# FFN down products of two rounds in one accumulation, high parts on ScalarE

## The chip, the cores and the metric

The kernel runs on the eight NeuronCores of one Trainium2 chip. Each core computes 128 rows of the output (its own tokens), and for that it computes the first block for all 1024 token slots (zeros stand ahead of the sequence, so that its own tokens come last); no core waits for another. The time is the device time in microseconds of the slowest core, from one launch of all eight. Of the engines, TensorE does the matmuls into PSUM, VectorE and ScalarE read PSUM, GpSimd (POOL) prepares weights, and SyncE (SP) issues the weight loads.

## The reference

Two transformer blocks on one sequence of 1024 tokens with a model width of 1024, all in float32. The first block has a token mixer (a gated causal convolution and an RWKV-7 recurrence) and then the channel mixer, which is what the change touches:

```python
def _channel_mixer(hn, w_up, ffn_conv_w, ffn_conv_b, w_down):
    f = jnp.einsum('btd,df->btf', hn, w_up)            # 1024 -> 2 * 2816
    f = _causal_dwconv(f, ffn_conv_w) + ffn_conv_b     # three taps along the tokens
    gate, up = jnp.split(f, 2, axis=-1)
    return jnp.einsum('btf,fd->btd', jax.nn.gelu(gate) * up, w_down)

h = h + _rms_norm(mix, post_mix_g)
ffn = _channel_mixer(_rms_norm(h, pre_ffn_g), w_up, ffn_conv_w, ffn_conv_b, w_down)
h = h + _rms_norm(ffn, post_ffn_g)
```

The second block has a sliding window attention, a forgetting attention, their gated mix, an MLP of width 4096 with squared ReLU, and a gated embedding. Its projections of all tokens follow the FFN directly (`in2` in the kernel).

## The kernel before

Activations lie as 8 tiles of 128 channels x 1024 tokens. Weights come in units of 128x1024 float32 (512 KB), 120 of them in one order: `w_raw[s] <- weights[n]`, with slot s = n % 2. To keep float32 accuracy with the faster matmul type, every operand is split into a high part (its rounding to float32r) and a low part (the rest), and every product is three matmuls: high x high, high x low, low x high. GpSimd does that for the weights (`split`, line 565): line 563 makes `w_hi` by a multiplication with ones, line 572 makes `w_lo` by a subtraction and raises `w_ready`. It may do so for unit n when the load has landed and unit n - 2, which used the same slot, is used up (`w_used` >= n - 1, raised by TensorE's last matmul of each unit). SP loads unit n when `w_ready` says that unit n - 2 is split.

The FFN has 22 rounds; round p takes 128 gate channels and 128 up channels. There are three units to a round: the gate tile (into `ps[0]`), the up tile (`ps[1]`) and the down unit, 8 blocks of 128x128 of `w_down`, one for each output tile. `ps` is the whole PSUM, four tiles of 128x1024. TensorE's order is: up units of round p (`up1`), then the down unit of round p - 1 (`down1`). A gate or up unit is 8 x 3 x 2 = 48 matmuls of 512 columns into one tile; the down unit has 8 output tiles of 6 matmuls, swinging between `ps[2]` and `ps[3]`, so that output tile m waits until VectorE has added tile m - 2 to `o1` in SBUF. All of them are recorded as line 601.

VectorE's order in round p (`round1`, line 1619): take the gate tile out of PSUM with the norm's factor (line 1634), three steps of the convolution (line 1624, then line 1628 twice, for `cg`); take the up tile out (line 1638); the eight additions of the down unit of round p - 1 (line 1645 in round 1, line 1647 after it); three steps of the convolution of the up part (`cu`, which is the tile `sq`); the product with gelu(`cg`) (line 1652); the low part of it (`f_lo`, line 1292). ScalarE does gelu (line 2236) and the high part `f_hi` (line 2238). `f_hi` and `f_lo` hold two rounds.

At the end, round 21 has its up units, then down 20 as ever, and then the last down unit by halves of 512 tokens (lines 1021 and 1664), so that the norm of the first half can begin while the second is computed: ScalarE squares each half tile (line 2194), TensorE sums the squares over the channels with a matmul of ones (`half_sum`, line 940), and VectorE and ScalarE go on to the residual, the next norm and its high and low parts (`half_residuals`, `half_norms`). At the FFN's start the same halves stand (`first_units`, line 979, which runs the first two units by halves with sums of squares in between); ScalarE ends that with the root of the whole norm, a logarithm and an exponential (lines 2201 and 2203).

The order of the work on every engine is written out by hand; engines meet in semaphores. `Steps` counts the steps of a stage on its semaphore: `d_f.at(p, "lo")` is the value after the step "lo" of round p.

## Time and profile before

| | |
|---|---|
| median of 3 runs | 1827.34 us (1826.88 to 1829.67) |
| the profiled execution | 1830.93 us |
| its span, slowest core (core 2) | 1829.1 us |
| spans of the cores | 1811.1 to 1829.1 us |
| TensorE busy | 1718.0 us, 94% |
| VectorE busy | 1199.0 us, 66% |
| GpSimd busy | 624.8 us, 34% |
| ScalarE busy | 463.2 us, 25% |
| instructions | 24679 |

The profile is of one execution, on its slowest core. Busy time is the sum of an engine's instruction times; of two neighbouring matmuls the end of one overlaps the start of the next, so the spacing of starts tells TensorE's rate. PE is TensorE, PEld its weight loads, DVE VectorE, ACT ScalarE, POOL GpSimd. PEclk, the granted clock, is the share of full speed that TensorE was given in a stretch. `L601` is line 601 of the kernel; "<-" behind an idle time names what ended it.

### The profile page before, as it was taken

The page shows a single profiled execution, that of the slowest core. Times are in us where ns is not written, and L with a number is a line of the kernel's source. Part 1 is how long each engine was busy: PE and PEld are TensorE (multiplying, and loading weights), DVE is VectorE, ACT ScalarE, POOL GpSimd, SP SyncE. Part 2 cuts the span into 40 slices and gives each one's busy share as a digit, 9 for nine tenths or more (in the row PEclk, how much of TensorE's full clock was granted, in tenths as well). Part 3 has the DMA queues.
Part 4 walks back from the last instruction along what each step waited for, and adds up shares of the span by engine and source line. Part 5 has one row for each costly group of instructions (what it writes and reads, how often), then busy time and mean ns, then how long its engine had stood idle before and what let it go on. Part 6 is the DMA issues. An engine that isn't in the chain of part 4 may idle for free.

```text
span 1829.1 us, 24679 instructions; the slowest of 8 cores (1811.1 to 1829.1 us)
## 1 busy us (share of the span) xinstructions
PE 1718.0 (94%) x10670; PEld 1309.3 (72%) x10670; DVE 1199.0 (66%) x1180; ACT 463.2 (25%) x629; POOL 624.8 (34%) x246
## 2 busy tenths in 40 slices
PE   5999999859987899999999999999997899999998
PEld 4777777757765657887877878878775478665784
DVE  5466689823344587878878878788787653233783
ACT  4444310023354252000000000000001650043773
POOL 2543444323323524444444444444443145000000
PEclk9999999979999999999999999999998999999887
DMA  5123253281235411111111111111111012483991
GB/s 165 46 87 98 87 156 82 78 223 66 95 95 173 168 35 47 47 46 47 47 46 47 49 55 46 47 46 47 46 47 46 12 38 78 157 303 128 338 322 53
DMA packets 77595, 175.62 MB, mean 96 GB/s; under 512 B 26408, under 2 KB 32936, under 8 KB 77488
## 3 DMA queue, kind: packets, MB, share of 16 engines
q1 hardware_dynamic: 43312, 137.44, 23.3%
q10 hardware_dynamic: 34176, 36.61, 6.5%
q8 instruction: 84, 1.38, 0.3%
q14 instruction: 23, 0.19, 0.0%
HBM read 154.07 MB, written 19.92 MB: 95 GB/s over the span
## 4 chain that ended last, share of the span: by engine, by line
PE 80%; DVE 10%; ACT 3%; DMA 2%; issue 2%; ACTq 1%; POOL 1%; SPq 0%; DVEq 0%; POOLq 0%
PE ps L601 47%; PE ps L1208 5%; PE ps L1037 4%; PE ps L1070 3%; PE ps L810 3%; PE ps L716 2%; DVE blk_x L1461 2%; PE ps L1084 2%; DVE blk_t L1458 2%; PE ps L953 2%; PE ps L940 2%; PE ps L993 2%; PE ps L623 1%; PE ps L749 1%; PE ps L1123 1%
## 5 line engine op out<-in xcount | busy, mean ns | idle before, releaser
L563 POOL TENSOR_TENSOR w_hi<-w_raw,cst 128x1024 fp32r<-128x1024 f32 x120 | 301.2, 2510 | 881.6 <-PE ps L601 569.0
L601 PE MATMUL ps<-u_hi,w_hi 128*128 128x512 f32 x1072 | 338.4, 397 | 28.9 <-DVE u_lo L1293 21.3
L601 PE MATMUL ps<-u_lo,w_hi 128*128 128x512 f32 x1072 | 332.3, 391 | 0.0
L601 PE MATMUL ps<-u_hi,w_lo 128*128 128x512 f32 x1072 | 331.9, 391 | 0.0
L572 POOL TENSOR_TENSOR w_lo<-w_raw,w_hi 128x1024 fp32r<-128x1024 f32 x120 | 314.5, 2621 | 9.4
L601 PEld LDWEIGHTS ps<-u_hi,w_hi 128*128 128x128 f32 x1072 | 201.5, 189 | 79.2 <-issue 22.4
L601 PEld LDWEIGHTS ps<-u_hi,w_lo 128*128 128x128 f32 x1072 | 202.5, 189 | 42.7
L601 PEld LDWEIGHTS ps<-u_lo,w_hi 128*128 128x128 f32 x1072 | 202.4, 189 | 42.6
L1647 DVE TENSOR_TENSOR o<-o,ps 128x1024 f32<-128x1024 f32 x160 | 195.4, 1221 | 37.8 <-PE ps L601 30.7
L2238 ACT ACTIVATE f_hi<-sq 128x1024 fp32r<-128x1024 f32 x22 | 23.3, 1061 | 476.1 <-DVE sq L1652 476.1
L601 PE MATMUL ps<-f_hi,w_hi 128*128 128x512 f32 x336 | 111.6, 413 | 0.0
L601 PE MATMUL ps<-f_lo,w_hi 128*128 128x512 f32 x336 | 104.5, 392 | 0.0
L601 PE MATMUL ps<-f_hi,w_lo 128*128 128x512 f32 x336 | 104.3, 392 | 0.0
L1628 DVE SCALAR_TENSOR_TENSOR sq<-fpu,par,sq 128x1024 f32<-128x1024 f32 x44 | 98.8, 2246 | 1.6
L1628 DVE SCALAR_TENSOR_TENSOR cg<-fpg,par,cg 128x1024 f32<-128x1024 f32 x44 | 98.8, 2245 | 1.6
L1292 DVE TENSOR_TENSOR own_lo<-ring,own_hi 128x1024 fp32r<-128x1024 f32 x64 | 75.7, 1221 | 21.9 <-ACT own_hi L2335 21.3
L601 PEld LDWEIGHTS ps<-f_hi,w_hi 128*128 128x128 f32 x336 | 54.3, 188 | 35.8 <-DVE o L1647 26.9
L601 PEld LDWEIGHTS ps<-f_lo,w_hi 128*128 128x128 f32 x336 | 63.1, 188 | 14.4
L601 PEld LDWEIGHTS ps<-f_hi,w_lo 128*128 128x128 f32 x336 | 63.1, 188 | 14.3
L2236 ACT ACTIVATE cg<-cg 128x1024 f32<-128x1024 f32 x22 | 23.3, 1061 | 191.2 <-DVE cg L1628 191.2
L2335 ACT ACTIVATE own_hi<-ring 128x1024 fp32r<-128x1024 f32 x64 | 65.8, 1055 | 19.9 <-PE ps L1208 19.9
L1638 DVE TENSOR_TENSOR fpu<-ps,rs 128x1024 f32<-128x1024 f32 x22 | 27.0, 1225 | 60.2 <-PE ps L601 60.2
(353 smaller groups left out, 2810.1 us busy)
## 6 DMA issues: line engine op xcount, KB each, us to landing
w_raw<-weights SPq DMA_DIRECT2D x120, 512.0 KB, 3.5
ring<-own_weights SPq DMA_DIRECT2D x114, 512.0 KB, 8.9
x<-xT SPq DMA_DIRECT2D x8, 512.0 KB, 12.7
o_scr<-o_st ACTq DMA_DIRECT2D x16, 256.0 KB, 2.4
o<-o_scr ACTq DMA_DIRECT2D x2, 2048.0 KB, 20.0
h<-xT ACTq DMA_DIRECT2D x8, 512.0 KB, 9.6
bon_scr<-q ACTq DMA_DIRECT2D x4, 512.0 KB, 2.6
kap_scr<-k_st ACTq DMA_DIRECT2D x4, 512.0 KB, 3.4
```

What stands on the lines that cost most here:

```text
L563: return nc.gpsimd.tensor_tensor(dst, src, ones, ALU.mult)
L572: nc.gpsimd.tensor_tensor(w_lo[s][:], w_raw[s][:], w_hi[s][:].bitcast(F32), ALU.subtract).then_inc(w_ready, 1)
L601: ins = mm(acc[:, c], w[s][:, k, :], x[:, c], start=start and j == 0, stop=stop and j == 2)
L716: ins = mm(dst[half_of(hh ^ across), j, :], a(r, j), b(r, j), start=t == 0, stop=t == len(terms) - 1)
L810: ins = mm(ps[1][:, HT:], w[n % 2][:, NP * (j % 2) + k, :], x[b][:, k, :], start=k + q == 0, stop=k == NP - 1 and q == 2)
L1037: ins = mm(ps[j % 2][:, c], w[n % 2][:, k, :], x[:, k, c], start=k == 0 and q == 0, stop=k == KT - 1 and q == 2)
L1070: ins = mm(acc[:, c], lhs, ring[n % RING][:, c], start=start, stop=stop)
L1208: ins = mm(acc[:, c], x[:, k, :], w[:, c], start=first and k + j == 0, stop=last and k == KT - 1 and j == 2)
L1292: return V.tensor_tensor(dst, src, hi.bitcast(F32), ALU.subtract)
L1628: V.scalar_tensor_tensor(out=dst[:], in0=src[:, q:T + q], scalar=par[:, bass.ds(tile_ + fc + 2 * NF1 * q, 1)], in1=dst[:], op0=ALU.mult, o ...
L1647: V.tensor_tensor(o1[:, m, :], o1[:, m, :], ps[2 + m % 2][:], ALU.add).then_inc(*d_fa.inc(f"add{m}"))
L2335: A(own_hi[n % HB][:], ring[n % RING][:], ACT.Copy).then_inc(*a_wh.inc("hi"))
```

## The change

Seven things are changed. (1) The unit order: the down blocks of rounds 2i and 2i + 1 lie in two units that follow the up units of round 2i + 2; each unit has four output tiles with both rounds' blocks. `up_unit(p)` is the number of round p's first unit. (2) TensorE's `joint_down` runs 12 matmuls into an output tile, over both rounds, before VectorE adds it. There are ten joints, for rounds 0 to 19; odd rounds have no down unit behind their up units. (3) VectorE's additions (`down_sum`) stand in even rounds behind each step of the second convolution, behind the product, and four of them behind the low part. (4) Rounds 20 and 21 are taken out of `joint_down`: after the last up units, the first four output tiles of round 20 are computed into all four PSUM tiles, and then by halves round 21's part is added to the same accumulation, the other four output tiles having both rounds in turn; round 21's product, high and low parts are done by halves. (5) The sums of squares at the FFN's end go to `ps[1]` and `ps[2]` and wait for all additions of the first half. (6) `w_hi` of the FFN's units from the third on (64 of 66) is made by ScalarE, in the order of `weight_high` calls, and GpSimd waits for it and makes only `w_lo`. (7) `f_hi` and `f_lo` hold three rounds (`FB`), `cg` moves to the tile `sums`, and `h` and three tiles behind it move by 64 bytes.

```diff
+FB = 3
+
+
+def up_unit(p):
+
+    return 2 * p if p < 2 else 6 * (p // 2) - 2 + 4 * (p % 2)
...
+
+ACT_HIGHS = range(U_FFN1 + 2, U_IN2)
...
-        f_hi = at("f_hi", [P, 2, T], A4, F32R)
-        f_lo = at("f_lo", [P, 2, T], A4 + 8, F32R)
-        fpg = at("fpg", [P, T + 2], A4 + 16)
-        fpu = at("fpu", [P, T + 2], A4 + 20.03125)
-        cg = at("cg", [P, T], A4 + 24.0625)
-        cu = sq
+        f_hi = at("f_hi", [P, FB, T], A4, F32R)
+        f_lo = at("f_lo", [P, FB, T], A4 + 12, F32R)
+        fpg = at("fpg", [P, T + 2], A4 + 24)
+        fpu = at("fpu", [P, T + 2], A4 + 28.03125)
+        cg, cu = sums, sq
...
+        LAST_TILES = (ps[2], ps[3], ps[0], ps[1])
...
                     pool.wait_ge(w_used, n - 1)
-                copy(w_hi[s][:], w_raw[s][:]).then_inc(*l_hi.inc("hi"))
-                pool.wait_ge(l_hi.sem, n + 1)
+                if n in ACT_HIGHS:
+                    pool.wait_ge(a_wh.sem, n - ACT_HIGHS[0] + 1)
+                else:
+                    copy(w_hi[s][:], w_raw[s][:]).then_inc(*l_hi.inc("hi"))
+                    pool.wait_ge(l_hi.sem, l_hi.emitted)
                 nc.gpsimd.tensor_tensor(w_lo[s][:], w_raw[s][:], w_hi[s][:].bitcast(F32), ALU.subtract).then_inc(w_ready, 1)
 
...
                 if m == 0:
-                    pe.wait_ge(*(a_gl.at(2 * NP - 1, "ln"), (half_var, b + 1), d_f.at(NF1 - 1, "evu"), d_f_last.at(KT * b + KT - 1, "add"))[q])
-                mm(ps[1 if q == 2 else 3][:, HALVES[b]], ptile("ones"), half_tile[m % 4], start=m == 0, stop=m == KT - 1).then_inc(half_added, 1)
+                    pe.wait_ge(*(a_gl.at(2 * NP - 1, "ln"), (half_var, b + 1), d_f_last.at(KT - 1, "add"), d_f_last.at(KT * b + KT - 1, "add"))[q])
+                mm(ps[1 + b][:, 0:HT] if q == 2 else ps[3][:, HALVES[b]], ptile("ones"), half_tile[m % 4], start=m == 0, stop=m == KT - 1).then_inc(half_added, 1)
 
             for b in range(2):
 
...
 
-            def down1(p, n, s, b):
-
-                parts = [(ps[2 + m % 2], f_hi[:, b, :], f_lo[:, b, :], True, True,
-                          [d_f.at(p, "lo")] * (m == 0) + ([d_fa.at(p, f"add{m - 2}")] if m > 1 else [d_fa.at(p - 1, f"add{m + 6}")] if p else []))
-                         for m in range(KT)]
-                for m, ins in unit(n, s, parts):
-                    if m < KT - 1:
-                        ins.then_inc(dn1, 1)
-                ins.then_inc(w_used, 1)
+            def joint_down(i, n):
+
+                for m in range(KT):
+                    u, g = n + m // 4, m % 4
+                    if g == 0:
+                        pe.wait_ge(w_ready, u + 1)
+                    if m == 0:
+                        pe.wait_ge(*d_f.at(2 * i + 1, "lo"))
+                    if m > 1 or i:
+                        pe.wait_ge(*(d_fa.at(i, f"add{m - 2}") if m > 1 else d_fa.at(i - 1, f"add{m + 6}")))
+                    for t in range(2):
+                        b = (2 * i + t) % FB
+                        for q, (w, x) in enumerate(((w_hi, f_hi), (w_hi, f_lo), (w_lo, f_hi))):
+                            for c in HALVES:
+                                ins = mm(ps[2 + m % 2][:, c], w[u % 2][:, 4 * t + g, :], x[:, b, c], start=t + q == 0, stop=t == 1 and q == 2)
+                    ins.then_inc(w_used if g == 3 else dn1, 1)
 
             def first_units(n0, q, xh, xl, st_lo):
...
             first_units(U_FFN1, 1, u2_hi, u2_lo, d_h1l)
-            n0 = U_FFN1 + 2
-            for i in range(0, (NF1 - 2) // 2):
-                for t in range(2):
-                    p = 2 * i + t + 1
-                    up1(p, n0 + 6 * i + 3 * t, (n0 + 3 * t) % 2)
-                    down1(p - 1, n0 + 6 * i + 3 * t + 2, (n0 + 3 * t) % 2, t)
-            n1 = n0 + 3 * (NF1 - 2)
-            up1(NF1 - 1, n1, n1 % 2)
-            down1(NF1 - 2, n1 + 2, n1 % 2, (NF1 - 2) % 2)
-
-
-            n = n1 + 3
-            pe.wait_ge(w_ready, n + 1)
-            pe.wait_ge(*d_f.at(NF1 - 1, "lo"))
+            for p in range(1, NF1):
+                n = U_FFN1 + up_unit(p)
+                up1(p, n, n % 2)
+                if p % 2 == 0:
+                    joint_down(p // 2 - 1, n + 2)
+            n1 = U_FFN1 + up_unit(NF1 - 1)
+
+            def last_down(p, m, b):
+
+                last = p == NF1 - 1
+                n = n1 + 2 + last
+                for q, (w, x) in enumerate(((w_hi, f_hi), (w_hi, f_lo), (w_lo, f_hi))):
+                    ins = mm(LAST_TILES[m % 4][:, HALVES[b]], w[n % 2][:, m, :], x[:, p % FB, HALVES[b]], start=not last and q == 0,
+                             stop=last and q == 2)
+                return ins
+
+            pe.wait_ge(w_ready, n1 + 3)
+            pe.wait_ge(*d_f.at(NF1 - 2, "lo"))
+            for m in range(4):
+                pe.wait_ge(*(d_fa.at(NF1 // 2 - 2, f"add{m + 6}") if m < 2 else d_f.at(NF1 - 1, ("evg", "evu")[m - 2])))
+                for b in range(2):
+                    last_down(NF1 - 2, m, b)
+            pe.wait_ge(w_ready, n1 + 4)
             for b in range(2):
+                pe.wait_ge(*d_fl.at(0, f"lo{b}"))
                 for m in range(KT):
-                    if m < 2:
-                        pe.wait_ge(*d_fa.at(NF1 - 2, f"add{m + 6}"))
-                    else:
-                        pe.wait_ge(*d_f_last.at(KT * b + m - 2, "add"))
-                    for q, (w, x) in enumerate(((w_hi, f_hi), (w_hi, f_lo), (w_lo, f_hi))):
-                        ins = mm(ps[2 + m % 2][:, HALVES[b]], w[n % 2][:, m, :], x[:, 1, HALVES[b]], start=q == 0, stop=q == 2)
-                    ins.then_inc(w_used if b and m == KT - 1 else dn_last, 1)
+                    if m > 3:
+                        pe.wait_ge(*d_f_last.at(KT * b + m - 4, "add"))
+                        ins = last_down(NF1 - 2, m, b)
+                        if b and m == KT - 1:
+                            ins.then_inc(w_used, 1)
+                    last_down(NF1 - 1, m, b).then_inc(w_used if b and m == KT - 1 else dn1, 1)
                     if b:
                         half_sum(2, 0, m)
...
 
-            def round1(p, n, t, first=False):
+            def round1(p, first=False, last=False):
+
+                n, t = U_FFN1 + up_unit(p), p % FB
 
                 def conv(dst, src, j, names):
                     fc = PAR["ffn_conv_w"]
                     tile_ = p + NF1 * j
                     V.tensor_scalar(dst[:], src[:, 2:], par[:, bass.ds(tile_ + fc + 4 * NF1, 1)],
                                     par[:, bass.ds(tile_ + PAR["ffn_conv_b"], 1)], ALU.mult, ALU.add).then_inc(*d_f.inc(names[0]))
+                    if j:
+                        down_sum(0)
                     for q in (1, 0):
                         dve.wait_ge(*d_f.at(p, names[1 - q]))
                         V.scalar_tensor_tensor(out=dst[:], in0=src[:, q:T + q], scalar=par[:, bass.ds(tile_ + fc + 2 * NF1 * q, 1)],
                                                in1=dst[:], op0=ALU.mult, op1=ALU.add).then_inc(*d_f.inc(names[2 - q]))
+                        if j:
+                            down_sum(2 - q)
+
+                def down_sum(m):
+
+                    if p == 0 or p % 2:
+                        return
+                    i = p // 2 - 1
+                    dve.wait_ge(*((w_used, n + 3 + m // 4) if m % 4 == 3 else (dn1, 6 * i + 3 * (m // 4) + m % 4 + 1)))
+                    if i == 0:
+                        V.tensor_copy(o1[:, m, :], ps[2 + m % 2][:]).then_inc(*d_fa.inc(f"add{m}"))
+                    else:
+                        V.tensor_tensor(o1[:, m, :], o1[:, m, :], ps[2 + m % 2][:], ALU.add).then_inc(*d_fa.inc(f"add{m}"))
 
                 dve.wait_ge(w_used, n + 1)
                 if not first:
...
                 V.tensor_tensor(fpu[:, 2:], ps[1][:], rs[:], ALU.mult).then_inc(*d_f.inc("evu"))
-                for m in () if first else range(KT):
-                    if m < KT - 1:
-                        dve.wait_ge(dn1, 7 * (p - 1) + m + 1)
-                    else:
-                        dve.wait_ge(w_used, n + 3)
-                    if p == 1:
-                        V.tensor_copy(o1[:, m, :], ps[2 + m % 2][:]).then_inc(*d_fa.inc(f"add{m}"))
-                    else:
-                        V.tensor_tensor(o1[:, m, :], o1[:, m, :], ps[2 + m % 2][:], ALU.add).then_inc(*d_fa.inc(f"add{m}"))
                 dve.wait_ge(*d_f.at(p, "evu"))
                 conv(cu, fpu, 1, ("cu1", "cu2", "cu3"))
                 dve.wait_ge(*d_f.at(p, "cu3"))
                 dve.wait_ge(*a_f.at(p, "gelu"))
+                if last:
+                    for b, c in enumerate(HALVES):
+                        V.tensor_tensor(cu[:, c], cu[:, c], cg[:, c], ALU.mult).then_inc(*d_fl.inc(f"prod{b}"))
+                    for b, c in enumerate(HALVES):
+                        dve.wait_ge(*a_fl.at(0, f"hi{b}"))
+                        lo_of(f_lo[:, t, c], cu[:, c], f_hi[:, t, c]).then_inc(*d_fl.inc(f"lo{b}"))
+                    return
                 V.tensor_tensor(cu[:], cu[:], cg[:], ALU.mult).then_inc(*d_f.inc("prod"))
+                down_sum(3)
                 dve.wait_ge(*a_f.at(p, "hi"))
                 lo_of(f_lo[:, t, :], cu[:], f_hi[:, t, :]).then_inc(*d_f.inc("lo"))
-
-            round1(0, U_FFN1, 0, first=True)
-            for i in range(0, (NF1 - 2) // 2):
-                for t in range(2):
-                    round1(2 * i + t + 1, U_FFN1 + 2 + 6 * i + 3 * t, (t + 1) % 2)
-            round1(NF1 - 1, U_FFN1 + 2 + 3 * (NF1 - 2), 1)
-            dve.wait_ge(*d_f.at(NF1 - 1, "lo"))
+                for m in range(4, KT):
+                    down_sum(m)
+
+            for p in range(NF1):
+                round1(p, first=p == 0, last=p == NF1 - 1)
             def last_sum(b, m):
-                dve.wait_ge(*((w_used, U_IN2) if b and m == KT - 1 else (dn_last, KT * b + m + 1)))
-                V.tensor_tensor(o1[:, m, HALVES[b]], o1[:, m, HALVES[b]], ps[2 + m % 2][:, HALVES[b]], ALU.add).then_inc(*d_f_last.inc("add"))
+                dve.wait_ge(*((w_used, U_IN2) if b and m == KT - 1 else (dn1, JOINT + KT * b + m + 1)))
+                V.tensor_tensor(o1[:, m, HALVES[b]], o1[:, m, HALVES[b]], LAST_TILES[m % 4][:, HALVES[b]], ALU.add).then_inc(*d_f_last.inc("add"))
 
             for m in range(KT):
                 last_sum(0, m)
-            half_residuals(2, last_sum, "post_ffn_g", "g_mix", d_h2, d_h2l, a_h2, u3_hi, u3_lo, [U_IN2 - 1, U_IN2 - 1])
+            half_residuals(2, last_sum, "post_ffn_g", "g_mix", d_h2, d_h2l, a_h2, u3_hi, u3_lo, [U_IN2 - 2, U_IN2 - 2])
             dve.wait_ge(half_rs, 6)
 
...
+            def weight_high(n):
+
+                act.wait_ge(w_landed[n % 2], 16 * (n // 2) + 16)
+                act.wait_ge(w_used, n - 1)
+                A(w_hi[n % 2][:], w_raw[n % 2][:], ACT.Copy).then_inc(*a_wh.inc("hi"))
 
             def round1(p, t):
+                n = U_FFN1 + up_unit(p)
+                weight_high(n + 2)
                 act.wait_ge(*d_f.at(p, "cg3"))
                 A(cg[:], cg[:], ACT.Gelu_apprx_tanh).then_inc(*a_f.inc("gelu"))
+                weight_high(n + 3)
+                if p == NF1 - 1:
+                    for b, c in enumerate(HALVES):
+                        act.wait_ge(*d_fl.at(0, f"prod{b}"))
+                        A(f_hi[:, t, c], cu[:, c], ACT.Copy).then_inc(*a_fl.inc(f"hi{b}"))
+                    return
                 act.wait_ge(*d_f.at(p, "prod"))
                 A(f_hi[:, t, :], cu[:], ACT.Copy).then_inc(*a_f.inc("hi"))
-
-            for i in range(0, NF1 // 2):
-                for t in range(2):
-                    round1(2 * i + t, t)
-            half_norms(2, ps[1], d_h2, a_h2, u3_hi, "g_mix")
+                if p and p % 2 == 0:
+                    for m in (4, 5):
+                        weight_high(n + m)
+
+            for p in range(NF1):
+                round1(p, p % FB)
+            half_norms(2, (ps[1][:, 0:HT], ps[2][:, 0:HT]), d_h2, a_h2, u3_hi, "g_mix")
...
         tile(w_up, FF1 + p * P)
-        if p:
-            rows([block(w_down, p - 1, m) for m in range(KT)])
-    rows([block(w_down, NF1 - 1, m) for m in range(KT)])
+        if p and p % 2 == 0:
+            for g in range(0, KT, 4):
+                rows([block(w_down, p - 2 + t, g + m) for t in range(2) for m in range(4)])
+    for p in (NF1 - 2, NF1 - 1):
+        rows([block(w_down, p, m) for m in range(KT)])
     w2 = a["w_in_2"][0]
     off = dict(zip(("qa", "ka", "va", "qb", "kb", "vb", "f", "g"), IN2_AT))
     for unit_ in IN2_ORDER:
```

## Rows read from the trace of the kernel before

**Rows 1.** The cores: span, mean granted clock of each.

```profile
core 1: 1811.1 us, clock 0.980
...
core 2: 1829.1 us, clock 0.968
```

**Rows 2.** The chain of waits by engine and by line (page, part 4).

```profile
PE 80%; DVE 10%; ACT 3%; DMA 2%; issue 2%; ACTq 1%; POOL 1%; SPq 0%; DVEq 0%; POOLq 0%
...
PE ps L601 47%; PE ps L1208 5%; PE ps L1037 4%; PE ps L1070 3%; PE ps L810 3%; PE ps L716 2%; DVE blk_x L1461 2%; PE ps L1084 2%; DVE blk_t L1458 2%; PE ps L953 2%; PE ps L940 2%; PE ps L993 2%; PE ps L623 1%; PE ps L749 1%; PE ps L1123 1%
```

**Rows 3.** Three stretches, core 2: us, PE, PEld, DVE, ACT, POOL busy, PEclk, DMA share, GB/s.

```profile
735.00:1380.00 645.00, 645.00 (x2781) 513.84 (x2780) 523.59 (x348) 41.37 (x39) 294.11 (x117) 1.00 0.15 48
...
1412.50:1416.00 3.50, 3.46 (x9) 2.61 (x9) 1.22 (x2) 0.63 (x1) 0.00 (x0) 0.54 0.00 0
...
1740.00:1790.00 50.00, 50.00 (x197) 40.85 (x196) 40.57 (x36) 35.08 (x34) 0.00 (x0) 0.81 0.97 316
```

**Rows 4.** Timeline of TensorE: start, us, instruction; an idle time ahead stands in brackets.

```profile
1021.66 0.62 PE L601 MATMUL ps<-f_hi,w_hi 128*128 128x512 f32 x2
...
1033.35 0.61 PE L601 MATMUL ps<-u_hi,w_hi 128*128 128x512 f32 x2
...
1055.11 0.61 PE L601 MATMUL ps<-f_hi,w_hi 128*128 128x512 f32 x2
```

**Rows 5.** Waits of the weight loads: us in total, times, longest.

```profile
PEld ps L601 <- DVE o L1647: 26.9, 91, 0.4
```

**Rows 6.** Groups of instructions: busy us, mean ns, idle before (page, part 5).

```profile
L1647 DVE TENSOR_TENSOR o<-o,ps 128x1024 f32<-128x1024 f32 x160 | 195.4, 1221 | 37.8 <-PE ps L601 30.7
...
L2238 ACT ACTIVATE f_hi<-sq 128x1024 fp32r<-128x1024 f32 x22 | 23.3, 1061 | 476.1 <-DVE sq L1652 476.1
```

**Rows 7.** Timeline of VectorE in rounds 1, 10 and 21.

```profile
721.03 1.23 DVE L1638 TENSOR_TENSOR fpu<-ps,rs 128x1024 f32<-128x1024 f32 x1 [0.81 <-PE ps L601]
...
1021.86 1.23 DVE L1638 TENSOR_TENSOR fpu<-ps,rs 128x1024 f32<-128x1024 f32 x1 [2.96 <-PE ps L601]
...
1034.69 1.93 DVE L1624 TENSOR_SCALAR sq<-fpu,par 128x1024 f32<-128x1024 f32 x1
...
1036.65 4.62 DVE L1628 SCALAR_TENSOR_TENSOR sq<-fpu,par,sq 128x1024 f32<-128x1024 f32 x2
...
1389.57 1.23 DVE L1638 TENSOR_TENSOR fpu<-ps,rs 128x1024 f32<-128x1024 f32 x1 [2.96 <-PE ps L601]
```

**Rows 8.** Timeline of TensorE and VectorE at the FFN's end.

```profile
1389.37 0.62 PE L601 MATMUL ps<-f_hi,w_hi 128*128 128x512 f32 x2
...
1412.54 0.77 PE L1021 MATMUL ps<-f_hi,w_hi 128*128 128x512 f32 x1 [11.35 <-DVE f_lo L1292]
...
1414.26 0.69 DVE L1664 TENSOR_TENSOR o<-o,ps 128x512 f32<-128x512 f32 x1 [1.83 <-PE ps L1021]
...
1421.21 1.02 PE L940 MATMUL ps<-sq,cst 128*128 128x512 f32 x2
...
1432.10 1.02 PE L940 MATMUL ps<-sums,cst 128*128 128x512 f32 x2
...
1444.68 0.79 PE L993 MATMUL ps<-u_hi,w_hi 128*128 128x512 f32 x1
```

**Rows 9.** Timeline of GpSimd in round 10.

```profile
1033.66 2.40 POOL L563 TENSOR_TENSOR w_hi<-w_raw,cst 128x1024 fp32r<-128x1024 f32 x1 [6.79 <-PE ps L601]
```

**Rows 10.** Timeline of VectorE in round 0.

```profile
706.71 0.81 DVE L1624 TENSOR_SCALAR sq<-fpu,par 128x1024 f32<-128x1024 f32 x1
...
707.56 2.61 DVE L1628 SCALAR_TENSOR_TENSOR sq<-fpu,par,sq 128x1024 f32<-128x1024 f32 x2
```

**Rows 11.** Timeline of ScalarE and TensorE at the FFN's start.

```profile
693.52 1.28 ACT L2203 ACT_TABLE_LOAD   x1
...
694.81 1.06 ACT L2203 ACTIVATE rs<-rs 128x1024 f32<-128x1024 f32 x1
...
698.92 0.72 PE L601 MATMUL ps<-u_hi,w_hi 128*128 128x512 f32 x2 [1.12 <-DVE fpg L1634]
```

25 lines of the change are left out of this document (14 added, 11 removed).

## The prediction

> **What bounds the kernel now.** I read the cores first: core 2 is the slowest, 1829.1 us at a mean granted clock of 0.968, while core 1 needs 1811.1 us at 0.980 [rows 1]. All times below are of core 2. The chain that ended last is TensorE's for 80%, and 47% of the span is line 601, the matmuls that the units go through [rows 2]. The FFN is 690 us of this: from 735 to 1380 us TensorE is never idle by the page's count, at a granted clock of 1.00 (its 2.4 GHz level), while VectorE is busy for 524 us, ScalarE for 41 and GpSimd for 294 [rows 3]. So the limit looks like TensorE alone; the spacing says otherwise. One up pair runs from 1033.35 to 1055.11 us: 96 matmuls in 21.76 us, 0.2267 us each [rows 4]. The down unit before it has 48 matmuls and should take 10.88 us, but it runs from 1021.66 to 1033.35, 11.69 us [rows 4]. What it waits for is VectorE's additions: TensorE's weight loads sat idle for them 91 times, 26.9 us in all (not all of that is lost, as the load runs ahead) [rows 5]. Per tile of the down product VectorE needs 1.22 us for the addition [rows 6] plus the signal each way, TensorE 6 x 0.2267 = 1.36 us, with two PSUM tiles to swing between: VectorE is slightly the slower.
>
> The loss from all rounds: the evacuation of the up tile (L1638) starts at 721.03 us in round 1 and at 1389.57 in round 21 [rows 7]. That is 20 periods of 33.43 us, where 144 matmuls are 32.64 us. So 0.79 us per round, 15.7 us in all.
>
> At the end of the FFN there is a second hole. After down 20 TensorE waits 11.35 us for round 21's convolution, product and low part, which stand behind eight additions on VectorE; the last down starts at 1412.54 [rows 8].
>
> **The change, part by part.**
>
> *Joint down products.* Matmuls are neither added nor removed: 96 per pair of rounds, now 12 to a tile. The full-size additions go from 168 to 80 (8 in each of 21 rounds, now 8 in each of 10 joints; the last 16 half-size ones stay): 88 x 1.22 = 107 us less on VectorE, worth nothing by itself, as VectorE has slack. What counts is that a tile now takes 12 x 0.2267 = 2.72 us and its addition still 1.22. But the additions now stand behind convolution steps, so I place them. T is the start of the joint unit. In the old trace the up tile's evacuation starts 0.20 us after the down unit's first matmul and takes 1.23 [rows 4, 7]. The bias step cu1 starts at T+1.45. GpSimd starts a split 0.3 us after the unit ends [rows 4, 9]; now ScalarE does 1.06 us of it first [rows 6], so GpSimd's low part runs from about T+1.4 to T+3.8. Does cu1 wait for it? In round 0, with GpSimd idle, cu1 took 0.81 us and two convolution steps 2.61 [rows 10]; in the rounds after, with splits beside them, they took 1.93 and 4.62, and cu1 ended 0.56 us past the end of GpSimd's instruction (1033.66 + 2.40) [rows 7, 9]. So cu1 ends at T+2.3 if it starts first, at T+4.4 if GpSimd does. Then add0 ends at T+4.15 (tile 0 is complete at T+2.9) or at T+5.65. Tile 2 would start at T+5.44: stall 0 or 0.35 us. The next ones, in the late case: cu2 to 7.0, add1 to 8.2 (tile 3 could start at 8.5), cu3 to 9.5, add2 to 10.8 (tile 4: 11.2), product to 12.1, add3 to 13.3 (tile 5: 14.0), low part behind ScalarE's high part to 14.6, add4 to 15.9 (tile 6: 16.7), then only additions of 1.22 in steps of 2.72. All in time. I take 0.2 us for each of 10 joints, 2.0 us; the bounds are 0 and 1.57 each, as its two down units stall now. Gain 15.7 - 2.0 = 13.7 us.
>
> The Trainium skill ("SBUF — State Buffer", "SBUF: two separate sides") says that VectorE and GpSimd share a port pair as an exclusive lock, taken by whichever starts first for its whole instruction. The 1.93 against 0.81 us of cu1 agrees. By it the race at T+1.4 is all or nothing, 0 or 3.5 us over ten joints; the traces of before do not show who wins.
>
> *High parts on ScalarE.* 64 copies of 128x1024, 1.06 us each by the row of f_hi [rows 6], on an engine that is idle for most of this stage. ScalarE's order matters, as each copy waits for a unit to be used and queues gelu and hi behind it. Round p, even: copy for joint unit 1 when the gate unit ends; gelu at about 7 us after that; copy for joint unit 2 at T; hi at T+12.1; copy for the next gate unit at T+13.2, low part to T+16.8, needed at T+21.8: 5 us of slack, the smallest of the steady state. The others are ready 4 us after a unit that lasts 10.9 us. In odd rounds the next evacuation waits for this round's low part, ready at T'+10.5 and due at T'+11.1; TensorE needs that buffer only at T'+21.8. SP's loads hang on w_ready as before, one unit ahead. Inside the FFN this costs nothing; cover gone, each microsecond beyond 5 costs ten.
>
> *Start.* The first copy now stands behind the last root on ScalarE, which ends at 694.81 + 1.06 = 695.87 us [rows 11]; then copy to 696.95, low part 2.4 us or a little more (the same size as the copy in [rows 9]), ready at 699.5. TensorE started this unit at 698.92 [rows 11]. Loss 0.65 us. Bounds: 0, and 3.2 if two table loads of 1.28 us had to go around the copy [rows 11]; I take none, since gelus and copies alternate from 735 to 1380 us and 39 instructions of 1.06 us fill all of ScalarE's 41.4 us [rows 3]. The second unit: gelu of round 0 started once its convolution was through, and that was before the evacuation that ended at 706.7 [rows 10], so by 705.5; even from there gelu, copy and low part take 1.06 + 1.06 + 2.6 and end by 710.3, needed at 699.6 + 10.9 = 710.5.
>
> *Last rounds.* Old: from the first matmul of down 20 (1389.37) to the end of the eighth half-sum (1432.10 + 0.87) is 43.6 us [rows 8]. New, from the same point: 4 tiles of round 20, 24 matmuls, 5.4 us; no additions stand in round 21, so evacuation to 1.43, cu1 to 4.4, cu2 and cu3 to 7.0, half a product 0.69 to 7.7, half a high part, an estimated 0.6, to 8.4, half a low part 0.69 to 9.15 (VectorE's halves by the half-size addition [rows 8]). TensorE resumes at 9.2: 3.8 us idle. Then 72 matmuls, 16.3 us, and eight half-sums at 0.87 each (the old steps are (1432.10 - 1421.21)/7 = 1.556 us, of which 0.68 is three matmuls [rows 8]), 7.0 us. The first half-sum now waits for all eight additions of the first half: 0.35 us. End at 32.9. Gain 10.7. After the old hole the granted clock is 0.54 for 3.5 us, nearly all of it at the 1.2 GHz level [rows 3], some 1.6 us lost; after 3.8 us the clock may or may not be down. I keep 10.0, bounds 9.1 and 10.7.
>
> Both last weight buffers are now held to the end of that loop, so the split of the next stage's first unit begins at about 32 and is ready at 38; TensorE asked for it at 1444.68, that is 55.3 - 10.7 = 44.6 in the new count [rows 8]. Covered by 7 us.
>
> **Sum.** 13.7 - 0.65 + 10.0 = 23.1 us. The profiled execution took 1830.93 us (span 1829.1 and 1.8 around it), 3.6 above the median of the runs shown, 1827.34. Taken from the median: 1804.3 us.
>
> **Rivals.**
> *The additions come late.* If GpSimd's low part met the convolution steps that stand between additions, one would take 3.3 us instead of 1.3 (4.62 for the two, 2.61 without [rows 7, 10]); add1 would then end at 10.2 against 8.5, 1.7 us per joint, 17 in all: 1821 us. For it: all of VectorE's order rests on the placement above. Against: GpSimd has one low part per unit now, at T+1.4 and T+14.4, not at T+5. 6%.
> *Slower by the clock.* A stage without gaps could be granted less. From 1740 to 1790 us this core has 0.81 for the whole stretch [rows 3]. At 0.81 the FFN's 690 us would grow by 160, and the time be about 1965; any mean below 1 - 23/690 = 0.967 makes the change a loss. Against: from 735 to 1380 it is 1.00 with matmuls 97.6% dense, and inside an up pair there are 96 of them without a gap. 3%.
> The Trainium skill ("TensorE: Matmul & The Clock Gate", Part 1) has a peak-current limiter that holds a die at 13/16 of the clock when three of its cores run dense matmuls. By that rule the FFN would be at 0.81 already before the change; the 1.00 over 645 us disagrees, the 0.81 near the end looks like it.
> *ScalarE's order holds up the weights.* A unit late by over 5 + 2.3 us per pair would eat the gain. Its in-order waits speak for it, the slack worked out above against. 2%, time 1827 to 1840.
> *Only the end gains*, each joint stalling 1.57 us as its two down units do now: 1827.3 - 10.0 + 0.65 = 1818 us. 6%.
> *The last stage's clock turns out otherwise.* Core 1 is 18 us shorter [rows 1]; the 0.81 of core 2 over 50 us near the end [rows 3] is worth 9.5 of them, and it may last longer; if the slow cores were granted more, 1795 to 1800. It has nothing to do with the change, but a shift of 23 us may touch it. 8%.
> My forecast has 75%, its own range 1801 to 1809. A measurement of this kernel tells about 0.2%, 3.7 us, from no change. Faster 0.94, same 0.02, slower 0.04. Eight in ten: 1798 to 1812.
>
> **What would show it.** Right: pairs of rounds of 65.3 to 65.7 us (twice 33.43 = 66.9 before); weight loads idle for VectorE's additions a few us instead of 27; cu1 at either 0.8 or 2.9 us and the steps at 1.3; one hole of about 4 us before the last down; TensorE at 1.00 in the FFN; 80 full-size additions instead of 168. Wrong: TensorE waiting for w_lo within the FFN, a step of 3.3 us between additions with a wait of TensorE behind it, a granted clock under 1.00 between 735 and 1380 us, or a hole of 8 us or more at the end.

## The result

The changed kernel takes 1808.64 us (median of 4 runs, 1806.19 to 1829.53); the ratio of its runs to those of the kernel before is 0.9883, 95% interval 0.9869 to 0.9898, so 1.2% faster: about 21 us, with 18.6 to 23.9 us in the interval, where 23.1 were forecast. The medians, 1827.34 us before and 1808.64 us now, lie 18.7 us apart. The time lies inside the range and 4.3 us above the forecast. In some executions the cores of one die run at a lower granted clock (here the one of 1829.53 us, cores 0 to 3 at 0.956 to 0.965); the ratios leave such executions out, and so do the times of the experiments below.

The profiled execution took 1808.51 us. Its slowest core is core 6; the cores take 1789.3 to 1806.7 us. Span and mean granted clock of core 2, the slowest before, and of core 6 (answers to [rows 1]):

```profile
core 2: 1803.8 us, clock 0.979
...
core 6: 1806.7 us, clock 0.980
```

No core stands out as core 2 did before. The page's chain by engine and by line (answers to [rows 2]) and its costliest groups (busy us, mean ns, idle before; answer to [rows 6]):

```profile
PE 77%; DVE 11%; DMA 3%; ACT 3%; issue 2%; ACTq 1%; POOL 1%; SPq 0%; DVEq 0%; POOLq 0%
PE ps L619 34%; PE ps L1001 12%; PE ps L1071 4%; PE ps L1242 3%; PE ps L828 3%; PE ps L734 2%; DVE blk_x L1495 2%; DVE blk_t L1492 2%; PE ps L1104 2%; PE ps L1118 2%; PE ps L971 2%; PE ps L958 2%; PE ps L1018 2%; PE ps L641 1%; PE ps L1037 1%
...
L2286 ACT ACTIVATE w_hi<-w_raw 128x1024 fp32r<-128x1024 f32 x64 | 67.7, 1058 | 266.5 <-PE ps L619 176.9
L1680 DVE TENSOR_TENSOR o<-o,ps 128x1024 f32<-128x1024 f32 x72 | 87.5, 1215 | 44.3 <-PE ps L1001 43.7
...
L1001 PEld LDWEIGHTS ps<-f_hi,w_hi 128*128 128x128 f32 x320 | 59.3, 188 | 16.1 <-DVE o L1680 3.9
...
L1660 DVE TENSOR_SCALAR sq<-fpu,par 128x1024 f32<-128x1024 f32 x22 | 63.2, 2872 | 0.8
```

Before, the down products were part of line 601's 47%; now they are line 1001's 12% beside line 619's 34%. The full-size additions are 72 here, and the first joint's 8 are plain copies (L1678), 80 in all as intended; the weight loads' idle time before them is 3.9 us in this group (0.4 more elsewhere), where it was 26.9 in [rows 5]. The last line is the one to follow: the bias step of the up half's convolution (cu1) takes 2.87 us on average, where it took 1.93 before [rows 7] and 0.81 with GpSimd idle [rows 10].

Two stretches of core 6 to set beside those of [rows 3], the second 5 us earlier (us, PE, PEld, DVE, ACT, POOL busy, PEclk, DMA share, GB/s):

```profile
735.00:1380.00 645.00, 644.86 (x2832) 530.64 (x2831) 402.82 (x275) 102.90 (x98) 141.85 (x59) 1.00 0.15 49
...
1735.00:1785.00 50.00, 48.26 (x214) 37.34 (x213) 38.00 (x34) 34.31 (x40) 0.00 (x0) 1.00 0.80 280
```

In the FFN VectorE is busy for 403 us instead of 524, GpSimd for 142 instead of 294, ScalarE for 103 instead of 41. TensorE keeps its 1.00 (the 2.4 GHz level), and in the last stage it has 1.00 where the slowest core before had 0.81.

To see where the time came from I cut every core's trace at three instructions that both kernels have: VectorE's first instruction of the FFN (the multiply that makes rs), the last evacuation of an up tile (round 21), and the next stage's first evacuation. In us, all eight cores unless a range or cores are named:

| stretch | before | after | difference |
|---|---|---|---|
| FFN: rs to the last up tile | 693.8 (693.4 to 694.4) | 681.8 | -12.0 |
| behind it, to the next stage's first evacuation | 93.1 to 93.9 | 86.0 to 86.4 | -7.0 |
| rest, most cores | 336.7 to 338.4 | 334.8 to 338.8 | 0 |
| rest, cores 2 and 3 of before | 346.4, 349.1 | - | |

By these stretches the change itself is worth 19.0 us. The slowest cores of the two profiled executions (2 before, 6 after) differ by 22.4: 11.9 and 6.7 from the first two stretches, 7.7 from the rest (346.4 to 338.8; core 2 had 0.81 there), less 3.9 that core 6 had lost before the FFN began (699.8 against 695.9). In this pair the last stage's clock, which the change does not touch, thus adds to the gain. Whether it also has a part in the 21 us of the ratio is not shown, as the interval holds 19.0 too.

### The profile page after: what moved, and what is told of

It is laid out like the page before. It is cut to its first block, busy times and chain, and to the rows that moved or that the text cites. A ratio compares the mean times of both kernels' runs of the same rounds, so it can differ in the third digit from the quotient of the medians.

```text
span 1806.7 us, 24657 instructions; the slowest of 8 cores (1789.3 to 1806.7 us)
## 1 busy us (share of the span) xinstructions
PE 1693.7 (94%) x10670; PEld 1308.0 (72%) x10670; DVE 1058.4 (59%) x1094; ACT 529.9 (29%) x694; POOL 454.3 (25%) x182
## 3 DMA queue, kind: packets, MB, share of 16 engines
q1 hardware_dynamic: 43312, 137.44, 23.9%
## 4 chain that ended last, share of the span: by engine, by line
PE 77%; DVE 11%; DMA 3%; ACT 3%; issue 2%; ACTq 1%; POOL 1%; SPq 0%; DVEq 0%; POOLq 0%
PE ps L619 34%; PE ps L1001 12%; PE ps L1071 4%; PE ps L1242 3%; PE ps L828 3%; PE ps L734 2%; DVE blk_x L1495 2%; DVE blk_t L1492 2%; PE ps L1104 2%; PE ps L1118 2%; PE ps L971 2%; PE ps L958 2%; PE ps L1018 2%; PE ps L641 1%; PE ps L1037 1%
## 5 line engine op out<-in xcount | busy, mean ns | idle before, releaser
L590 POOL TENSOR_TENSOR w_lo<-w_raw,w_hi 128x1024 fp32r<-128x1024 f32 x120 | 301.3, 2511 | 576.4 <-ACT w_hi L2286 572.0
L578 POOL TENSOR_TENSOR w_hi<-w_raw,cst 128x1024 fp32r<-128x1024 f32 x56 | 143.9, 2570 | 469.7 <-PE ps L619 196.0
L2286 ACT ACTIVATE w_hi<-w_raw 128x1024 fp32r<-128x1024 f32 x64 | 67.7, 1058 | 266.5 <-PE ps L619 176.9
L1680 DVE TENSOR_TENSOR o<-o,ps 128x1024 f32<-128x1024 f32 x72 | 87.5, 1215 | 44.3 <-PE ps L1001 43.7
L1001 PE MATMUL ps<-f_hi,w_hi 128*128 128x512 f32 x320 | 99.8, 393 | 0.1
L1001 PE MATMUL ps<-f_lo,w_hi 128*128 128x512 f32 x320 | 98.7, 390 | 0.0
L1001 PE MATMUL ps<-f_hi,w_lo 128*128 128x512 f32 x320 | 98.6, 389 | 0.0
L1685 DVE TENSOR_TENSOR fpg<-ps,rs 128x1024 f32<-128x1024 f32 x22 | 27.0, 1225 | 100.7 <-PE ps L619 100.5
L1689 DVE TENSOR_TENSOR fpu<-ps,rs 128x1024 f32<-128x1024 f32 x22 | 26.9, 1225 | 83.4 <-PE ps L619 83.4
L1001 PEld LDWEIGHTS ps<-f_hi,w_hi 128*128 128x128 f32 x320 | 59.3, 188 | 16.1 <-DVE o L1680 3.9
L1660 DVE TENSOR_SCALAR sq<-fpu,par 128x1024 f32<-128x1024 f32 x22 | 63.2, 2872 | 0.8
```

Source lines behind the costliest of these rows:

```text
L578: return nc.gpsimd.tensor_tensor(dst, src, ones, ALU.mult)
L590: nc.gpsimd.tensor_tensor(w_lo[s][:], w_raw[s][:], w_hi[s][:].bitcast(F32), ALU.subtract).then_inc(w_ready, 1)
L1001: ins = mm(ps[2 + m % 2][:, c], w[u % 2][:, 4 * t + g, :], x[:, b, c], start=t + q == 0, stop=t == 1 and q == 2)
L1660: V.tensor_scalar(dst[:], src[:, 2:], par[:, bass.ds(tile_ + fc + 4 * NF1, 1)], par[:, bass.ds(tile_ + PAR["ffn_conv_b"], 1)], ALU.mult, A ...
L1680: V.tensor_tensor(o1[:, m, :], o1[:, m, :], ps[2 + m % 2][:], ALU.add).then_inc(*d_fa.inc(f"add{m}"))
L2286: A(w_hi[n % 2][:], w_raw[n % 2][:], ACT.Copy).then_inc(*a_wh.inc("hi"))
```

## Inside a joint

VectorE, GpSimd and the TensorE rows that matter, in the joint of core 6 that starts at T = 1009.46 (start, us, instruction, idle ahead in brackets):

```profile
1009.46 0.62 PE L1001 MATMUL ps<-f_hi,w_hi 128*128 128x512 f32 x2
...
1014.44 0.61 PE L1001 MATMUL ps<-f_hi,w_lo 128*128 128x512 f32 x2
1015.07 0.73 PE L1001 MATMUL ps<-f_hi,w_hi 128*128 128x512 f32 x2
...
1009.65 1.22 DVE L1689 TENSOR_TENSOR fpu<-ps,rs 128x1024 f32<-128x1024 f32 x1 [4.00 <-PE ps L619]
1010.92 2.97 DVE L1660 TENSOR_SCALAR sq<-fpu,par 128x1024 f32<-128x1024 f32 x1
1013.81 1.21 DVE L1680 TENSOR_TENSOR o<-o,ps 128x1024 f32<-128x1024 f32 x1
1014.94 1.27 DVE L1666 SCALAR_TENSOR_TENSOR sq<-fpu,par,sq 128x1024 f32<-128x1024 f32 x1
1016.14 1.21 DVE L1680 TENSOR_TENSOR o<-o,ps 128x1024 f32<-128x1024 f32 x1
...
1010.95 2.39 POOL L590 TENSOR_TENSOR w_lo<-w_raw,w_hi 128x1024 fp32r<-128x1024 f32 x1 [8.48 <-ACT w_hi L2286]
```

Read it from the bottom. GpSimd's low part runs from 1010.95 to 1013.34. cu1 is noted from 1010.92, 0.03 us earlier, and yet ends only at 1013.89, 0.55 behind GpSimd's end: it was held until GpSimd was through. Addition 0 ends at 1015.02 = T+5.56. TensorE's third tile, which would start at 1014.90 (0.45 after 1014.44), starts at 1015.07 and its first pair of matmuls takes 0.73 instead of 0.62: about 0.3 us lost. From there on all is in time. A pair of rounds, from 1009.46 to the next joint's first matmul:

```profile
1075.05 0.62 PE L1001 MATMUL ps<-f_hi,w_hi 128*128 128x512 f32 x2
```

65.59 us, against 288 x 0.2267 = 65.28 without a stall.

Is it the same in every joint? One line's durations, shortest, median and longest:

```profile
L1660 DVE TENSOR_SCALAR sq<-fpu,par x22: 812/2969/2974, 707.6 to 1382.8; 128x1024 f32<-128x1024 f32 x22
```

The shortest is round 0's. The median is the longest to within 0.01 us, and the 63.2 us of the group above are 0.81 and 21 times 2.97. There is no race at this place.

## The FFN's end

TensorE, VectorE and GpSimd of core 6 from the last up tile's evacuation on; T is 1381.36, the first matmul of down 20 (answers to [rows 8]):

```profile
1382.82 2.97 DVE L1660 TENSOR_SCALAR sq<-fpu,par 128x1024 f32<-128x1024 f32 x1
...
1390.70 0.47 PE L1037 MATMUL ps<-f_hi,w_hi 128*128 128x512 f32 x1 [3.73 <-DVE f_lo L1326]
...
1391.93 0.49 PE L1037 MATMUL ps<-f_hi,w_lo 128*128 128x512 f32 x1
1392.22 0.63 PE L1037 MATMUL ps<-f_hi,w_hi 128*128 128x512 f32 x1
1392.64 0.63 PE L1037 MATMUL ps<-f_lo,w_hi 128*128 128x512 f32 x1
...
1401.63 1.10 PE L958 MATMUL ps<-sq,cst 128*128 128x512 f32 x2 [0.19 <-DVE o L1712]
...
1422.15 2.68 POOL L590 TENSOR_TENSOR w_lo<-w_raw,w_hi 128x1024 fp32r<-128x1024 f32 x1
...
1422.66 2.71 DVE L1621 TENSOR_TENSOR h<-h,o 128x512 f32<-128x512 f32 x1
...
1426.67 0.69 DVE L1621 TENSOR_TENSOR h<-h,o 128x512 f32<-128x512 f32 x1
...
1426.75 2.07 PE L958 MATMUL ps<-sums,cst 128*128 128x512 f32 x2 [3.21 <-ACT sums L2242]
...
1430.48 1.42 PE L1018 MATMUL ps<-u_hi,w_hi 128*128 128x512 f32 x1
```

The one hole is 3.73 us and ends at T+9.34 (forecast 3.8 and 9.2). About 1.2 us behind it the matmuls' starts go from 0.23 to 0.43 us apart, TensorE's 1.2 GHz level, and stay so for 3.3 us. The eight half-sums end at T+34.85 where 32.9 was forecast. Then the first addition of the residual (h<-h,o) takes 2.71 us instead of 0.69, with a GpSimd low part of the next stage's second unit beside it (it ends 0.54 us behind that one's end), and the norm's products behind it come late. The next stage's first product starts at T+49.1, 6.2 us earlier than before (T+55.3) instead of 10.7.

So three costs were to be explained: the late addition in each joint, the slow matmuls behind the hole, the long residual. And one gain: is it really VectorE's additions that the joints took off TensorE?

## The experiments

The stretches are those of the table above: **FFN** (693.8 before, 681.8 after) and **behind it** (93.3 and 86.3). Cores agree to about 0.3 us where no range is given, so these resolve far smaller costs than whole runs do.

**1. The high parts alone.** The kernel before, with the FFN units' high parts on ScalarE:

```diff
+ACT_HIGHS = range(U_FFN1 + 2, U_IN2)
...
-                copy(w_hi[s][:], w_raw[s][:]).then_inc(*l_hi.inc("hi"))
-                pool.wait_ge(l_hi.sem, n + 1)
+                if n in ACT_HIGHS:
+                    pool.wait_ge(a_wh.sem, n - ACT_HIGHS[0] + 1)
+                else:
+                    copy(w_hi[s][:], w_raw[s][:]).then_inc(*l_hi.inc("hi"))
+                    pool.wait_ge(l_hi.sem, l_hi.emitted)
```

> The kernel before, with only the high parts of the FFN's units 3 to 66 moved to ScalarE. Theory A (VectorE's additions hold each round, the high parts on ScalarE give nothing): from the first to the last evacuation of the up tile 684 us stays within 1 us, rounds 33.4 us; the FFN's start 0.6 us later, the hole before the last down about 1 us shorter; ratio to before 0.999 to 1.001. Rival B (GpSimd holding VectorE up is what costs, and the moved high parts are half of the gain): rounds at 33.0 us or less, ratio 0.996 or less.

Measured: 1827.10 us, ratio 1.0002 (0.9990 to 1.0013). FFN 694.3 to 695.0, behind it 93.2 to 93.9. The waits of the weight loads of core 0 (us in total, times, longest; answer to [rows 5]), and the durations of cu1 there:

```profile
PEld ps L606 <- DVE o L1652: 27.9, 96, 0.4
...
L1629 DVE TENSOR_SCALAR sq<-fpu,par x22: 806/809/1868, 699.3 to 1398.6; 128x1024 f32<-128x1024 f32 x22
```

The additions hold TensorE as before, although cu1 takes 0.81 us here: its wait for GpSimd is not what costs in the kernel before. The high parts alone bring nothing and cost 0.7 us, about the late start of the first unit. The hole before the last down stays at 11.35 us, where the expectation had it 1 us shorter.

**2. The joints alone.** The changed kernel, with every high part back on GpSimd:

```diff
-ACT_HIGHS = range(U_FFN1 + 2, U_IN2)
+ACT_HIGHS = range(0)
...
             def weight_high(n):
 
+                if n not in ACT_HIGHS:
+                    return
```

> The changed kernel with all high parts back on GpSimd. Theory A: the joint works without ScalarE; GpSimd holds the port for 4.8 instead of 2.4 us, but starts 1.1 us earlier, so the bias step ends at about 3.3 us after the joint's start and the first addition at 4.6, in time for tile 2 at 5.4: pairs of rounds of 65.3 to 65.8 us (65.6 in the changed kernel), start 0.6 us earlier; ratio to before 0.985 to 0.989. Rival B: the high parts on GpSimd push the additions late, pairs of 66.3 us or more, ratio 0.992 or more.

Measured: 1805.00 us, ratio 0.9848 (0.9786 to 0.9910). FFN 677.9, that is 15.9 below before and 3.9 below the changed kernel; behind it 87.0 to 87.8. TensorE waits for no addition at all. The timeline of VectorE and GpSimd in one joint (core 1):

```profile
1009.68 1.80 DVE L1660 TENSOR_SCALAR sq<-fpu,par 128x1024 f32<-128x1024 f32 x1
1011.41 1.21 DVE L1680 TENSOR_TENSOR o<-o,ps 128x1024 f32<-128x1024 f32 x1
1012.54 2.29 DVE L1666 SCALAR_TENSOR_TENSOR sq<-fpu,par,sq 128x1024 f32<-128x1024 f32 x1
...
1008.53 2.41 POOL L578 TENSOR_TENSOR w_hi<-w_raw,cst 128x1024 fp32r<-128x1024 f32 x1 [5.47 <-PE ps L619]
1011.02 2.73 POOL L590 TENSOR_TENSOR w_lo<-w_raw,w_hi 128x1024 fp32r<-128x1024 f32 x1
```

With its own high part first, GpSimd starts 1.2 us earlier, cu1 ends 0.54 behind that instruction (1011.48 and 1010.94), and addition 0 is through at T+4.40 instead of T+5.56 (T is 1008.22 here). The next low part costs the convolution step 1.0 us, where there is slack. The gain comes from the joints; the high parts on ScalarE take 3.9 us of it away in the FFN. At its end they give some of that back: with GpSimd doing both parts of the last units the hole is 4.58 us instead of 3.73, and the stretch behind the FFN 0.7 to 1.5 us longer. TensorE of core 0 at that place:

```profile
1371.17 0.47 PE L1037 MATMUL ps<-f_hi,w_hi 128*128 128x512 f32 x1 [4.58 <-DVE f_lo L1326]
```

**3. Half the addition, no joints.** The kernel before, with a shorter VectorE instruction in place of the joints; it leaves out half of each sum, so only its times count:

```diff
-V.tensor_tensor(o1[:, m, :], o1[:, m, :], ps[2 + m % 2][:], ALU.add).then_inc(*d_fa.inc(f"add{m}"))
+V.tensor_tensor(o1[:, m, 0:HT], o1[:, m, 0:HT], ps[2 + m % 2][:, 0:HT], ALU.add).then_inc(*d_fa.inc(f"add{m}"))
```

> The kernel before, with the FFN's additions of rounds 2 to 21 over the first 512 of 1024 columns only (0.69 instead of 1.22 us each; half of the sums is left out). Theory A: the stall of 0.79 us per round is VectorE's additions, so rounds fall to 32.64 us, first to last evacuation to about 668.5 us (684.3 before), and the hole before the last down falls by some 4 us, as VectorE reaches the convolution earlier; ratio about 0.989 to 0.991. Rival: the stall is TensorE's own, from changing the PSUM tile every six matmuls; then rounds stay at 33.4.

Measured: 1812.38 us, ratio 0.9889 (0.9828 to 0.9951). FFN 678.7, so 15.1 lower; behind it 92.3 to 93.1, only some 0.7 lower. The group of the additions:

```profile
L1647 DVE TENSOR_TENSOR o<-o,ps 128x512 f32<-128x512 f32 x160 | 110.0, 688 | 96.8 <-PE ps L601 94.1
```

0.69 us instead of 1.22, and the stall that the prediction put at 15.7 us is gone without any joint. Behind the FFN the expectation missed: the eight additions of down 20 end when TensorE's eighth tile does, 8 x 1.36 us, however short each addition is. The hole is 11.35 us here too. It is thus made by the order (round 21's steps behind those additions), not by the additions' length.

**4. Additions first.** The changed kernel, with all eight additions of a joint ahead of the up tile's convolution steps, and ScalarE's copy moved ahead of its f high part to keep the order of the waits:

```diff
                 V.tensor_tensor(fpu[:, 2:], ps[1][:], rs[:], ALU.mult).then_inc(*d_f.inc("evu"))
...
+                for m in range(KT):
+                    down_sum(m)
...
-                        if j:
-                            down_sum(2 - q)
```

> The changed kernel with all eight additions of a joint ahead of the second convolution instead of behind its steps, and ScalarE's high parts of the next two units ahead of the activations' high part. Theory A: additions need no fine placing once a tile takes 2.72 us; the first now ends at 4.2 us after the joint's start, no stall, pairs of 65.3 us (65.6 in the changed kernel), some 3 us less in all; ratio 0.985 to 0.988. Rival: the convolution pushed to the end of the joint makes the low part or the next gate tile late and TensorE waits for it, pairs of 66.5 us or more.

Measured: 1803.04 us, ratio 0.9846 (0.9751 to 0.9942). FFN 678.5; behind it 86.3, on two cores 84.7. VectorE in one joint (core 0):

```profile
1010.17 1.22 DVE L1676 TENSOR_TENSOR o<-o,ps 128x1024 f32<-128x1024 f32 x1 [1.50 <-PE ps L1001]
...
1027.63 0.81 DVE L1660 TENSOR_SCALAR sq<-fpu,par 128x1024 f32<-128x1024 f32 x1
```

Each addition follows its tile, 1.50 us idle before each; cu1, in the joints now far from GpSimd, takes 0.81. The additions behind the convolution steps were no gain here: put ahead of them they are 3.3 us better.

**5. cu1 first.** Does the late addition come from cu1's wait for GpSimd? The changed kernel, in which GpSimd's low part beside cu1 waits for it:

```diff
+JOINT_SECONDS = {U_FFN1 + up_unit(p) + 3: p for p in range(2, NF1, 2)}
...
+                if n in JOINT_SECONDS:
+                    pool.wait_ge(*d_f.at(JOINT_SECONDS[n], "cu1"))
```

> The changed kernel, with GpSimd's low part of the second unit of each pair of rounds held back until the second convolution multiply (cu1) of that round is done. Theory A: in the changed kernel cu1 takes 2.97 us since it meets that low part, so the first addition starts late and TensorE loses 0.32 us for each pair member; held back, cu1 takes 0.8 us, the additions are on time, and the FFN goes from 681.8 to about 678.5 us, as in the kernel with the additions first. Rival B: the low part then falls on the next convolution step (cu2) and delays a later addition by as much: the FFN stays at 681.8 us or more, and the convolution step after cu1 shows 2.5 us or more.

Measured: 1802.77 us in one run. FFN 678.5 as expected; behind it 86.3 to 86.4 on five cores, 87.0 and 87.1 on cores 7 and 2, and 84.7 on core 6. One joint of core 5, VectorE and then GpSimd:

```profile
1006.10 0.81 DVE L1663 TENSOR_SCALAR sq<-fpu,par 128x1024 f32<-128x1024 f32 x1
1007.55 1.22 DVE L1683 TENSOR_TENSOR o<-o,ps 128x1024 f32<-128x1024 f32 x1 [0.64 <-PE ps L1004]
1008.69 1.88 DVE L1669 SCALAR_TENSOR_TENSOR sq<-fpu,par,sq 128x1024 f32<-128x1024 f32 x1
...
1007.08 2.40 POOL L593 TENSOR_TENSOR w_lo<-w_raw,w_hi 128x1024 fp32r<-128x1024 f32 x1 [9.45 <-DVE sq L1663]
```

cu1 is back at 0.81. The low part now runs under the addition, which reads PSUM and is not slowed (1.22), and costs the convolution step behind it 0.6 us, which is slack. Rival B falls. With experiment 2 this splits the 3.9 us of the high parts: 3.3 for cu1's wait in the joints (681.8 to 678.5), 0.6 for the late start (678.5 to 677.9).

**6. The late low part.** The changed kernel, in which GpSimd's low part of the next stage's second unit waits for the fifth residual addition. (The 4 in the edit counts from 0; the expectation says the fourth, and it calls the long addition the second, which is the first in the timeline above.)

```diff
+                if n == U_IN2 + 1:
+                    pool.wait_ge(*d_h2.at(4, "res"))
```

> The changed kernel, with GpSimd's low part of the unit after the next stage's first (a 128x1024 subtraction of weights) held back until the fourth residual addition is done. Theory A: the second residual addition of the profiled core took 2.71 us instead of 0.69 because that low part ran beside it; held back, all residual additions take about 0.7 us and the stretch from the last evacuation of the up products to the next stage's first evacuation is 2.0 us shorter (86.3 to about 84.3 us). Rival B: the long residual has another cause, or the low part, now later, is what the second unit's matmuls wait for: the stretch stays at 86.3 us or grows. The FFN before it stays at 681.8 us by both.

Measured: 1804.61 us in one run. FFN 681.8; behind it 84.6 on three cores and 84.7 on two, 85.5 on core 4, and 83.1 and 83.0 on cores 3 and 1. The first and the fifth residual addition of core 0 (the three between them take 0.69 as well) and GpSimd's low part:

```profile
1412.85 0.69 DVE L1623 TENSOR_TENSOR h<-h,o 128x512 f32<-128x512 f32 x1
...
1421.58 0.69 DVE L1623 TENSOR_TENSOR h<-h,o 128x512 f32<-128x512 f32 x1
...
1422.42 2.38 POOL L592 TENSOR_TENSOR w_lo<-w_raw,w_hi 128x1024 fp32r<-128x1024 f32 x1 [10.17 <-DVE h L1623]
```

The residuals are short and the stretch is 1.7 us shorter (2.0 expected). Core 1's further 1.6 us is a hint for the next one. Its TensorE had the same hole of 3.73 us, but its clock did not fall behind it. The 5 us from the restart on, core 0 and then core 1 (columns as in [rows 3]):

```profile
1381.00:1386.00 5.00, 5.00 (x16) 3.92 (x17) 2.90 (x5) 1.70 (x3) 0.00 (x0) 0.66 0.00 0
...
1387.00:1392.00 5.00, 5.00 (x23) 4.09 (x23) 3.71 (x6) 2.54 (x4) 0.00 (x0) 1.00 0.00 0
```

The same hole and the same work: 16 matmuls at a granted clock of 0.66 on core 0, 23 at 1.00 on core 1.

**7. The hole filled.** The changed kernel, with 15 matmuls of 128x512 put into TensorE's idle time; they write half of a product tile that is overwritten afterwards:

```diff
+                    for _ in range(15 if m == 3 and b else 0):
+                        mm(LAST_TILES[3][:, HALVES[1]], w_hi[n1 % 2][:, 3, :], f_hi[:, (NF1 - 2) % FB, HALVES[1]], start=True, stop=True)
                     last_down(NF1 - 2, m, b)
```

> The changed kernel, with 15 matmuls of 128x512 more (they write half of a product tile that is overwritten afterwards, so no value changes) put just before the last group of the last rounds, where TensorE stands idle for 3.73 us until the low part of f is there. Theory A: the granted clock fell to half after that idle time and cost about 1.9 us in the matmuls behind it; with the idle time filled the clock stays at 1.00, the matmuls behind it come every 0.22 us, and the stretch up to the next stage's first evacuation falls from 86.3 to about 84.4 us. Rival B: the half clock has another cause and stays (0 us gained), or the added matmuls run past the moment at which f is ready and cost what they overrun, up to 0.5 us.

Measured: 1805.77 us in one run. FFN 681.8; behind it 84.7 to 84.8 on every core, 1.6 below the changed kernel. TensorE of core 2:

```profile
1390.77 0.47 PE L1037 MATMUL ps<-f_hi,w_hi 128*128 128x512 f32 x1 [0.34 <-DVE f_lo L1328]
...
1392.22 0.39 PE L1037 MATMUL ps<-f_hi,w_hi 128*128 128x512 f32 x1
...
1400.05 1.10 PE L958 MATMUL ps<-sq,cst 128*128 128x512 f32 x2 [0.19 <-DVE o L1714]
```

The restart comes as late as before (the filler does not help f to be ready), but now no matmul behind it is at the low level, and the sum behind the loop starts 9.28 us after the restart instead of 10.93. That is all of the gain. The window from 1391 to 1396 us in the changed kernel and then in this one (columns as in [rows 3]): PEclk 0.66 and 1.00, 16 and 23 matmuls.

```profile
1391.00:1396.00 5.00, 5.00 (x16) 3.98 (x15) 2.90 (x5) 2.09 (x4) 0.00 (x0) 0.66 0.00 0
```
```profile
1391.00:1396.00 5.00, 5.00 (x23) 4.13 (x23) 3.64 (x6) 2.53 (x4) 0.00 (x0) 1.00 0.00 0
```

**8. All three together.** High parts on GpSimd but for the last unit's (the diff), and the edits of experiments 6 and 7:

```diff
-ACT_HIGHS = range(U_FFN1 + 2, U_IN2)
+ACT_HIGHS = range(U_IN2 - 1, U_IN2)
```

> The changed kernel with three edits together: the high parts of the FFN's units back on GpSimd but for the last one, the late low part of the run before last, and the filled idle time. If the three costs found are separate they add up: FFN 681.8 to 677.9 us, the stretch behind it 86.3 to 84.3 by the late low part and to about 82.4 with the clock kept, in all 7.8 us less than the changed kernel, about 1800.7 us, ratio to the kernel before 0.985 (0.984 to 0.986). Rival: the costs are not separate (the next stage's first products then wait for something else, such as the unit's low part or the norm), and the stretch behind the FFN stays above 84 us: 1802.5 us or more.

Measured: 1799.48 us (1797.51 to 1821.10 in 6 runs), ratio to before 0.9874 (0.9832 to 0.9915); the median alone would give 1799.48 / 1827.51 = 0.985, as expected, and the one run at 1821.10 (cores 0 to 3 at a clock of 0.963 to 0.970) raises the ratio and widens the interval. FFN 677.9, behind it 83.0 on every core: 3.9 and 3.3 us below the changed kernel, where 1.65 and 1.7 add up to 3.35 (the expectation had 82.4, from larger shares of both). The three costs are separate.

Then this kernel and the changed one in the same rounds:

> The changed kernel once more, unedited, so that it is timed on the same chip and in the same rounds as the kernel with the three edits. Both theories: 1806 to 1809 us, ratio to the kernel before 0.989; FFN 681.8 us, the stretch behind it 86.3 us.

> The kernel with the three edits once more, in the same rounds as the changed kernel. Theory A: the stages' 7.2 us (3.9 in the FFN, 3.3 behind it) are what the whole kernel gains, so its median stands 7 to 8 us below that of the changed kernel, near 1800 us, ratio to the kernel before about 0.985. Rival B: the last stage, whose length differs by core with the granted clock, gives back part of it, and the gain is below 5 us.

Measured: the changed kernel 1808.36, 1810.38 and 1813.55 us, ratio 0.9900 (0.9823 to 0.9976); the other 1797.70, 1799.66 and 1804.75 us, ratio 0.9838 (0.9777 to 0.9899). The medians are 10.7 us apart, with three runs each and a spread of 5 and 7 us; the stages say 7.2 (681.8 to 677.9 on every core, and 86.3 to 83.0; behind the FFN three cores of the changed kernel are at 84.7, 87.1 and 87.2, by their clock behind the hole). No sign is left that the last stage gave the gain back, but the intervals overlap too much to exclude it.

## Why the prediction came out as it did

**The stall, 15.7 us: right.** Experiment 3 takes 15.1 of it away with a shorter addition and nothing else; experiment 2 takes it away with joints alone (FFN 15.9 lower).

**The new stall, 0.2 us per joint: low.** From TensorE's first matmul of the FFN to the first of down 20 it was 690.45 us (1389.37 - 698.92 in [rows 8, 11]) and is 677.95: 12.5 us gained where 13.7 stood in the sum, so 0.32 per joint. My late case was 0.35 and describes each joint nearly to the step (add0 at T+5.65, found T+5.56), though its two times, 5.65 and 5.44, differ by 0.21 only and the working does not say where the rest comes from. The step that failed is the choice between the two cases. I took a value in between, as for a coin that falls differently each time; it fell ten times the same way. By the Trainium skill ("SBUF — State Buffer", "SBUF: two separate sides") whichever of the two starts first gets the shared ports for its whole instruction. The trace agrees on the whole instruction and not on who gets it, if its start times are taken at their word: cu1 starts 0.03 us ahead and waits some 2.2 us.

**ScalarE's high parts, "costs nothing" inside the FFN: wrong.** They cost 3.3 us there, which is the new stall of the joints once more, and 0.6 at the start, 3.9 in all (experiments 2 and 5); at the FFN's end they give 0.7 to 1.5 back (experiment 2). The working had the fact in it, a GpSimd start at T+1.4 instead of T+0.3, and booked it under the joints as if it were given. With GpSimd doing both parts its first instruction ends at T+2.7 and cu1 soon behind; ScalarE's 1.06 us in front moves the only remaining GpSimd instruction right over cu1, and the 2.4 us saved on GpSimd were of no use in the joints. I looked for a cost in ScalarE's own queue (its 5 us of slack held) and not in what the shift of its successor would meet. The start itself was right in size: first matmul 3.62 us behind the last root (699.79 to 703.41) against 3.05, 0.57 where 0.65 was forecast, and no table load was on the way.

**The last rounds, 10.0 us: right to the restart, then too much.** Hole 3.73 and restart at T+9.34 are as worked out. To the eighth half-sum the gain was 43.6 - 34.85 = 8.75, below the lower bound of 9.1: I had allowed up to 1.6 us for the clock but kept only 0.7, and the filler shows 1.65. On the few cores where the clock held (cores 1 and 3 in experiment 6) the 1.6 us come back. The remaining 0.3 us is the later restart and small steps.

**"Covered by 7 us": the step that failed at the end.** The next stage's first unit was ready at T+38.4, as forecast (38), long before it was used. But the step looked only at when weights are ready. Both buffers come free only when the loop ends, so GpSimd's four instructions for the next stage's first two units stand in one row from T+33.6 to T+43.5, and the norm's first step on VectorE is at T+40.5. Before, GpSimd was through at T+47.8 and that step came at T+49.3; two lines of core 2 (T = 1389.37):

```profile
1434.84 2.35 POOL L572 TENSOR_TENSOR w_lo<-w_raw,w_hi 128x1024 fp32r<-128x1024 f32 x1
...
1438.62 0.75 DVE L1582 SCALAR_TENSOR_TENSOR o<-o,par,rs 128x512 f32<-128x512 f32 x1 [8.74 <-ACT rs L2203]
```

The norm moved ahead by 8.7 us and GpSimd by 4.3: that is how they met. One residual addition took 2.71 us instead of 0.69; experiment 6 gives back 1.7. The 8.75 us gained up to the eighth half-sum less these 1.7 are the 7.0 of the table, where 10.0 were forecast. (The norm's own small products behind that are at the half clock, 2.07 us for two matmuls where core 2 of before has 1.12; but core 0 of before has 2.07 as well, so this counts against the change on some cores only.)

**The sum.** 12.5 - 0.6 + 7.0 = 18.9, the 19.0 of the table, where 23.1 were forecast; the 4.2 us between are the miss of 4.3 us in the time. The last stage's clock, the rival that had nothing to do with the change, shows in the profiled pair alone: with core 2's 0.81 in the trace of before and none after, these two differ by more than the change is worth, 22.4 us. The medians, from which the forecast was taken, lie 18.7 us apart.

**The rivals.** Late additions (1821), only the end (1818), ScalarE's order (1827 and more) and the FFN's clock (about 1965) are all excluded by single lines: additions waited for 4.3 us in all, the FFN 12.0 us shorter, PEclk 1.00 from 735 to 1380 us. On the last stage, the 0.81 stands on cores 2 and 3 before, while cores 0 and 1 of the same die had 1.00 from 1740 to 1790 us (counted from each core's own start, so that the stretches need not be simultaneous). In experiment 1 it is the other way round: cores 0 and 1 had 0.81 there, cores 2 and 3 had 1.00. By the Trainium skill ("TensorE: Matmul & The Clock Gate", Part 1) a peak-current limiter takes a whole die to 13/16 of the clock once three of its cores run dense matmuls. The level, 0.81, agrees; two cores of a die at a time do not. Core 1 of before:

```profile
1740.00:1790.00 50.00, 48.23 (x213) 37.07 (x212) 37.59 (x33) 34.60 (x40) 0.00 (x0) 1.00 0.77 257
```

Core 2 is in [rows 3]. What makes the clock of some cores fall there, in some executions and not in others, stays open.

## What to carry to other kernels

When work moves to an idle engine, ask what the next engine in its chain will now stand beside, not only whether the new one has room: 2.4 us less work on GpSimd cost 0.3 us per joint, because what was left of it slid over the instruction that VectorE's first addition stands behind, while an addition out of PSUM would have run beside it unharmed. And when a weight split counts as covered, check what it now overlaps as well as when it is ready; a stage that ends earlier pulls other things over it.

## What the runs showed of the hardware

- A VectorE instruction that reads SBUF alone and meets a GpSimd one waits for all of it: cu1 ends 0.54 to 0.56 us behind GpSimd's end before, after and in experiment 2, even when its noted start is 0.03 us ahead; an addition with one operand in PSUM ran beside GpSimd at its full 1.22 us.
- After a TensorE hole of 3.73 us the granted clock fell about 1.2 us behind the restart, for 3.3 us, and cost 1.65 us; the same hole left the clock at 1.00 on some cores (two of eight in experiment 6) and had it down from the restart on others (0.50 over 1.2 us on core 2 in experiment 5, whose stretch was 87.1 us against 86.3). With the hole filled no core lost it there (84.7 to 84.8 us on all eight).
- ScalarE goes between gelu and copy through the whole FFN, 64 copies at 1.058 us each, with one table load between 700 and 1395 us, the first gelu's (1.28 us, at 700.75, beside GpSimd's low part), all in core 6.
